# Eight-core hybrid encoder step: first head group reordered, and sample rows of V from unsplit weights on four column groups

## The chip, the cores and the metric

The kernel runs on all 8 cores of one Trainium2 chip. Each core takes one block of 128 prompt positions and the 16 positions of one sample sequence (144 "own" rows), and all 1024 prompt positions where keys and values need them. The metric is the device time of the slowest core in microseconds. Below, PE is TensorE, PEld its weight load, DVE is VectorE, ACT is ScalarE, POOL is GpSimd and SP is SyncE, which issues most transfers.

## What is computed

One layer over a prompt (1 x 1024 x 1024) and eight sample sequences (16 rows each, with cached keys and values). The input is RMS-normed and goes through one combined projection into four head groups: A (stick-breaking attention), C (differential attention), D (forgetting attention, with log forget gates from 4 further columns) and B (sliding-window attention with sinks, two key/value heads). The reference, cut to what matters here:

```python
xn = _rmsnorm(h, g_attn)
aq, ak, av, bq, bk, bv, cq, ck, cv, dq, dk, dv, dlogf = _project(xn, w_in, b_f)
a_out = _stick_breaking(aq, a_k, a_v, q_pos, k_pos)
c_out = _rmsnorm(_diff_attention(cq, c_k, c_v, q_pos, k_pos, lam, rel_bias), diff_gain) * (1.0 - lam_init)
f_cum = jnp.cumsum(lf_all, axis=1)
d_out = _forgetting_attention(dq, d_k, d_v, q_pos, k_pos, f_cum[:, -s:], f_cum)
o = jnp.concatenate([a_out, b_out, c_out, d_out], axis=-1)
h = h + o @ w_out
h = h + jnp.square(jax.nn.relu(_rmsnorm(h, g_mlp) @ w_up)) @ w_down
h = h + jax.nn.sigmoid(h @ w_ple_gate) * (p_l @ w_ple_proj)
```

The new keys and values of every group and the gates are outputs too.

## The kernel before

**Two phases.** The first phase computes projections and attention of the groups in the order A, C, D, B. The second (from L1640 on) is the output projection, the MLP and the gated embedding, a chain of matmuls of 144 columns that stream their weights through a second ring. The change touches the first phase only.

**The order of the work** is one list, `schedule()`, and every engine walks through it and does its own part of each step. So the list fixes the order on each engine's queue. `project(g)` lists the projections of a group: V (values, one step per tile of 128 rows, tile 8 is the 16 sample rows), W (a weight tile is split in a high and a low part), K (keys of feature half j, chunk n of 260 rows), Q (queries of the own rows). `merge` lays the attention steps of the group before between them, by ticks: each V, K, Q, PLE or HALF step is one tick. Attention steps are S (scores), X, XM, X2, X3 (the softmax or its kin on ACT and DVE), T (weights turned on PE) and O (weights by values). TAB is a table lookup at the start, F and FT turn sums of the gates into columns and rows, G makes the gates, CN and HN norm the heads of group C, PLE and HALF are projections that need no group B.

**Products.** Values and keys are made in three products of fp32r halves (`three`, L1099 to L1102): high x high, high x low, low x high, for each of 8 blocks of 128 features, so 24 products for a tile. A value tile has the rows of x as stationary operand (128 rows, or 16 for tile 8) and 256 weight columns as the moving one (260 in group D, whose last 4 are the gates). Group B computes 256 columns also in its value tiles 6 and 7, of which the last 128 are values. Queries are single fp32 products from unsplit weights (L1155); one fp32 product is two records in the trace.

**Banks.** Every projection writes one of two PSUM banks in turn: step n waits (`bank_free`) until step n - 2 has been read. Values are read by ACT (`values_out`), keys and queries by DVE (`keys_out`, `queries_out`).

**Group A at the start.** x comes in four chunks of 260 columns (`x_chunk`, L1447), each turned into x_hi by ACT (XS, L671) and x_lo by DVE (L823). The staging areas of the chunks are buffers that are free then; chunk 2's is the key buffer of group A, so no key of A is projected before all chunks are through. Values 0 and 1 run ahead in two halves of the features (`first_values`), then values 2 to 8, then keys and queries. The root mean squares come from rows of x that are loaded once more (`x_rows`, L1455, four row tiles in `work`) and squared in the SQ steps by ACT and POOL; rows 4 to 8 wait for the squares of four tiles earlier. R makes the reciprocal root as columns, RT turns it into rows with PE and DVE. Group A's keys, queries and values are written unscaled and scaled afterwards: keys and queries by DVE (L849, L853) at RT, values by POOL (L548, L549) at RT. Groups C, D, B are scaled when they are read out of the bank.

**SP's queue** loads the ring of four weight tiles (L1460, `tile_used` waits for the use of the tile four before) with the x chunks, rows and constants between the first of them: w_v, x chunk 0, w_v, x chunks 1 to 3, rows 0 to 3, constants, then w_k, rows 4 to 8, w_k, and so on. Chunk 3 waits until chunk 0 is through.

**Group D's scores** (L1249 to L1262) add for each head a product with the cumulated gates (L1259), in two halves of 512 columns, and for the second half a mask by a 512-column product with the rounded identity (L1262). POOL turns the mask of group A into that of D after A's last scores (`change_mask`). The slot mask of the first 512 columns already comes in row 64 of the picker's operand (POOL, FT step, L646 to L650).

Of the kernel before, what the change touches and what calls it, by code (L numbers as in the profile page):

```python
# [39 lines left out]
P = 128  # L40
# [78 lines left out]

def key_blocks(g):  # L120
    return (0,) if g == "B" else (0, 1)
# [44 lines left out]
def schedule():  # L166
    def project(g):
# [4 lines left out]
        if g == "A":  # L172

            out = [("TAB",), ("W", "v", g, 0), ("XS", 0, 0), ("W", "v", g, 1), ("XS", 0, 1), v[0], ("E", 0)]
            out += [v[1], ("XS", 1, 0), ("XS", 1, 1), ("E", 1), v[2], ("XS", 2, 0), ("E", 2), ("XS", 2, 1), v[3], ("E", 3), ("XS", 3, 0)]
            out += [v[4], ("E", 4), ("XS", 3, 1), v[5], ("E", 5), ("W", "k", g, 0), v[6], ("E", 6), v[7], ("SQ", 0), ("SQ", 1), ("E", 7), v[8], ("SQ", 2), ("SQ", 3), ("E", 8)]
            squares = [[("SQ", 4)], [("SQ", 5)], [("SQ", 6), ("SQ", 7)], []]
            for n, item in enumerate(k[0]):
                out += [item] + squares[n]
            out += [("W", "k", g, 1)] + q + [k[1][0], ("SQ", 8), ("R",), ("W", "v", nxt, 0), k[1][1], ("W", "v", nxt, 1), ("RT",)]  # L180
            return out + k[1][2:]
        elif g != "B":
            v = v[:2] + [("W", "k", g, 0)] + v[2:]
# [44 lines left out]
def encoder(nc, i, o):  # L228
    with ExitStack() as ctx:
# [5 lines left out]
        PROJ = numbered(s for s in SCHED if s[0] in ("V", "K", "Q", "TAB", "F", "FT", "O", "PLE", "HALF", "HN"))  # L235
# [50 lines left out]
        with ExitStack() as mem, ExitStack() as early:  # L286
# [21 lines left out]
            flat = [KT[1][:, :, :].rearrange("p a n -> p (a n)"), V[1][:, :, :].rearrange("p a n -> p (a n)")[:, 0:KD * CH], KT[0][:, :, :].rearrange("p a n -> p (a n)")]  # L308
# [39 lines left out]
            rstd = sb("x_rstd", [P, TOK], until=early)  # L348
            xsum, rcol = sb("x_squares_sums", [P, 9], until=early), sb("x_rstd_columns", [P, 9], until=early)
# [8 lines left out]
            x_in, x_rest = [sem(f"x_chunk_in{c}") for c in range(4)], sem("x_first_chunk_second_half_in")  # L358
# [23 lines left out]
            mask_set = sem("own_mask_changed")  # L382
# [110 lines left out]
            def keys_scaled(eng, g, j=0):  # L493

                evacuated(eng, first_key(g, j))
                if g == "A" and j == 0:
                    eng.wait_ge(k_scaled, 1)
# [3 lines left out]
            def pool_steps(pool, steps):  # L501
# [40 lines left out]
                def store_values(g):  # L542
                    x, at = BUF[g], (P if g == "B" else 0)
                    evacuated(pool, ("V", g, 8))
                    if g == "A":
                        pool.wait_ge(n_col, 1)
                        v, rest = V[x][:, 0:SLOTS, :], V[x][0:DEC_S, SLOTS, :]
                        nc.gpsimd.tensor_tensor(rest, rest, rcol[0:DEC_S, SLOTS:].broadcast_to((DEC_S, 2 * P)), ALU.mult).then_inc(v_scaled, 1)  # L548
                        nc.gpsimd.tensor_tensor(v, v, rcol[:, 0:SLOTS].unsqueeze(2).broadcast_to((P, SLOTS, 2 * P)), ALU.mult).then_inc(v_scaled, 1)  # L549
                        pool.wait_ge(v_scaled, 2)  # L550
# [20 lines left out]
                def finish_bias(g):  # L571
                    pool.wait_ge(bias_in[g], 80)
                    if g == "B":
                        pool.wait_ge(f_slots, 3)
# [29 lines left out]
                def change_mask():  # L604

                    pool.wait_ge(s_full, SCORES["A", SAMPLE - 1, 0] + 1)
                    pool.wait_ge(mask_in, 64)
                    nc.gpsimd.tensor_copy(mask[:, 3 * P:], own_masks[:, 1, :]).then_inc(mask_set, 1)

# [1175 lines left out]
```

## Time and profile before

| | |
|---|---|
| median of 3 runs | 437.49 us (437.08 to 439.67) |
| the profiled execution's own time | 438.66 us |
| its span on the slowest core (core 4) | 436.8 us |
| spans of the 8 cores | 429.7 to 436.8 us |
| PE busy in the span | 417.3 us (96%) |
| mean granted TensorE clock of core 4 | 0.980 of full speed |
| DVE, ACT, POOL busy | 39%, 29%, 14% |
| moved by DMA | 71.61 MB |

The span is from the first to the last instruction on the core; the rest of the execution's time (438.66 - 436.8 = 1.86 us) lies around it. A matmul record's duration is modelled and overlaps its neighbours; the distance between starts is what a product costs. A granted clock of 1.00 is 2.4 GHz, of 0.50 is 1.2 GHz.

### The profile page before, as it was taken

The numbers are of one execution on the slowest core, as the hardware profiler recorded it, in microseconds if no ns is written. First come the engines' busy times: TensorE is split into PE (matmuls) and PEld (weight loads), VectorE is DVE, ScalarE is ACT, GpSimd is POOL, SyncE is SP. The second block draws the span as 40 slices with busy tenths as digits, with TensorE's granted clock in tenths as the row PEclk, the third lists the DMA queues.
The fourth block names the chain that finished last, engine by engine and source line by source line (L and its number), as shares of the span: only waits on it lengthen the run. The fifth ranks groups of instructions, "written<-read, shape, count | busy, mean of one in ns | idle before, by whom it ended". The sixth has DMA issues, their size and how long they took to land.

```text
span 436.8 us, 8188 instructions; the slowest of 8 cores (429.7 to 436.8 us)
## 1 busy us (share of the span) xinstructions
PE 417.3 (96%) x3425; PEld 392.9 (90%) x3425; DVE 168.7 (39%) x352; ACT 125.7 (29%) x272; POOL 60.1 (14%) x77
## 2 busy tenths in 40 slices
PE   9899889699999999999999999999999999999992
PEld 8799889599899988889997778999999999999992
DVE  2665418364655348556434425441111100000035
ACT  2674303083731244415223435231111100000022
POOL 0004524400015100010064100000000000000032
PEclk9999989699999999999999999999999999999998
DMA  6992997411002501000540179887887837778501
GB/s 171 266 297 90 284 266 219 172 54 44 2 14 86 206 15 48 2 17 2 194 125 2 26 201 333 313 262 275 259 275 267 272 133 283 262 250 317 201 2 55
DMA packets 25925, 71.61 MB, mean 164 GB/s; under 512 B 3648, under 2 KB 9896, under 8 KB 25888
## 3 DMA queue, kind: packets, MB, share of 16 engines
q1 hardware_dynamic: 22528, 64.57, 44.9%
q0 software_dynamic: 2976, 6.22, 4.8%
q8 instruction: 28, 0.46, 0.5%
q10 hardware_dynamic: 384, 0.29, 0.2%
q14 instruction: 9, 0.07, 0.1%
HBM read 69.43 MB, written 3.32 MB: 167 GB/s over the span
## 4 chain that ended last, share of the span: by engine, by line
PE 79%; DMA 8%; DVE 5%; ACT 4%; SPq 2%; issue 1%; DVEq 0%; ACTq 0%
PE scores L1631 32%; PE projected L1100 9%; PE projected L1101 8%; PE projected L1102 8%; PE projected L1155 4%; PE scores L1249 4%; PE turned L1276 3%; DMA weight_ring<-w_k 3%; PE projected L1294 2%; DMA weight_ring<-w_q 2%; DMA keys_turned<-x_turned 2%; PE projected L1330 2%; PE scores L1652 2%; DVE keys_turned L849 1%; SPq L1455 1%; DMA work<-x_rows 1%
## 5 line engine op out<-in xcount | busy, mean ns | idle before, releaser
L1100 PE MATMUL projected<-w_values_hi,x_hi 128*128 128x256 f32 (+3 forms) x240 | 71.1, 296 | 6.4 <-DVE keys_turned L889 3.6
L1101 PE MATMUL projected<-w_values_lo,x_hi 128*128 128x256 f32 (+3 forms) x240 | 69.1, 288 | 0.0
L1102 PE MATMUL projected<-w_values_hi,x_lo 128*128 128x256 f32 (+3 forms) x240 | 69.1, 288 | 0.0
L1631 PE MATMUL scores<-h_times_gain,weight_ring 128*128 128x144 f32 x512 | 63.0, 286 | 0.0
L1631 PE MATMUL scores<-hidden,weight_ring 128*128 128x144 f32 x512 | 62.9, 286 | 0.0
L1631 PEld LDWEIGHTS scores<-h_times_gain,weight_ring 128*128 128x128 f32 x512 | 62.9, 190 | 0.0
L1631 PEld LDWEIGHTS scores<-hidden,weight_ring 128*128 128x128 f32 x512 | 62.8, 190 | 0.0
L1100 PE MATMUL projected<-x_hi,w_keys_hi 128*128 128x260 f32 x192 | 55.4, 289 | 0.1
L1102 PE MATMUL projected<-x_hi,w_keys_lo 128*128 128x260 f32 x192 | 54.2, 282 | 0.0
L1101 PE MATMUL projected<-x_lo,w_keys_hi 128*128 128x260 f32 x192 | 54.2, 282 | 0.0
L1100 PEld LDWEIGHTS projected<-w_values_hi,x_hi 128*128 128x128 f32 (+1 forms) x240 | 44.0, 183 | 10.6 <-issue 4.7
L1101 PEld LDWEIGHTS projected<-w_values_lo,x_hi 128*128 128x128 f32 (+1 forms) x240 | 44.1, 184 | 0.8
L1102 PEld LDWEIGHTS projected<-w_values_hi,x_lo 128*128 128x128 f32 (+1 forms) x240 | 44.1, 184 | 0.7
L1100 PEld LDWEIGHTS projected<-x_hi,w_keys_hi 128*128 128x128 f32 x192 | 36.1, 188 | 0.5 <-issue 0.2
L1101 PEld LDWEIGHTS projected<-x_lo,w_keys_hi 128*128 128x128 f32 x192 | 36.2, 188 | 0.0
L1102 PEld LDWEIGHTS projected<-x_hi,w_keys_lo 128*128 128x128 f32 x192 | 36.1, 188 | 0.0
L1505 POOL TENSOR_SCALAR x_own<-h_times_gain,gain_columns 128x144 f32<-128x144 f32 x8 | 5.5, 688 | 181.7 <-DVE h_times_gain L1600 181.7
L1589 DVE SCALAR_TENSOR_TENSOR hidden_relu<-scores,rms 128x144 f32<-128x144 f32 x32 | 9.7, 307 | 47.9 <-PE scores L1631 47.9
L1593 DVE TENSOR_TENSOR h_turned<-scores,h_turned 128x144 f32<-128x144 f32 x8 | 2.5, 308 | 60.3 <-PE scores L1631 60.3
L1530 ACT ACTIVATE hidden<-hidden_relu 128x144 f32<-128x144 f32 x32 | 10.1, 322 | 47.6 <-DVE hidden_relu L1589 47.6
L1533 ACT ACTIVATE x_own<-scores 128x144 f32<-128x144 f32 x8 | 2.3, 290 | 74.4 <-PE scores L1631 74.4
L1155 PE MATMUL projected<-x_own_normed,weight_ring 128*128 128x144 f32 x128 | 18.7, 307 | 3.3 <-DMA weight_ring<-w_q 3.3
(245 smaller groups left out, 582.8 us busy)
## 6 DMA issues: line engine op xcount, KB each, us to landing
weight_ring<-w_up SPq DMA_DIRECT2D x32, 512.0 KB, 4.9
weight_ring<-w_down SPq DMA_DIRECT2D x32, 512.0 KB, 4.7
weight_ring<-w_v SPq DMA_DIRECT2D x8, 512.0 KB, 5.2
work<-x_rows SPq DMA_DIRECT2D x8, 512.0 KB, 10.2
weight_ring<-w_q SPq DMA_DIRECT2D x8, 512.0 KB, 5.6
weight_ring<-w_out SPq DMA_DIRECT2D x8, 512.0 KB, 11.0
weight_ring<-w_ple_gate SPq DMA_DIRECT2D x8, 512.0 KB, 5.9
weight_ring<-w_k SPq DMA_DIRECT2D x6, 512.0 KB, 7.9
```

What stands on the lines that cost most here:

```text
L1100: nc.tensor.matmul(out, ah, bh, start=first, stop=False)
L1101: nc.tensor.matmul(out, ah, bl, start=False, stop=False)
L1102: return nc.tensor.matmul(out, al, bh, start=False, stop=last)
L1155: last = nc.tensor.matmul(bank(step)[:, 0:OWN], ring[:, t % RING, k * P:k * P + P], xown[:, k, :], start=k == 0, stop=k == KD - 1)
L1249: last = nc.tensor.matmul(scores_of(g, y, m)[:, cols], QT[x][rows, y // 2, 0:P], KT[x][rows, y // 2, cols], start=True, stop=g == "C", ski ...
L1276: last = nc.tensor.transpose(tb[0:hi - lo, y * P:(y + 1) * P], probs(g, u)[:, lo:hi], ident)
L1294: last = nc.tensor.matmul(bank(step)[HD * half:HD * half + HD, 0:P], V[x][:, SLOTS - nb + y, at:at + HD], PT[:, half, first:first + P], st ...
L1330: last = nc.tensor.matmul(bank(step)[:, 0:OWN], w[:, at:at + P], oT[:, k, :], start=n == 0, stop=n == 3)
L1530: nc.scalar.activation(hid[:, f, :], up[:, f % 4, :], ACT.Square).then_inc(hid_done, 1)
L1589: nc.vector.scalar_tensor_tensor(up[:, f % 4, :], product_bank(("up", f)), 0.0, r[:, 0, :], ALU.max, ALU.mult).then_inc(product_read(("up" ...
L1631: last = nc.tensor.matmul(product_bank(step), w[:, (k % KD) * P:(k % KD) * P + P], operand[:, k, :], start=k == 0, stop=k == blocks - 1)
L1652: last = nc.tensor.matmul(product_bank(step), w[:, at:at + P], oT[:, k, :], start=n == 0, stop=n == 3)
```

## The change

1. Group A: keys of feature half 0 are projected between the values, chunk by chunk. Chunk 2 of x is staged in `work` and not in A's key buffer; the rows of x then wait until chunk 2 is through (`x_lo` at 24). w_k comes before chunk 1, chunk 1 in two halves. Values 2 and 3 run in halves as 0 and 1 did. Rows 4 to 8 are asked for behind both w_q tiles.
2. Scaling of A: keys of half 0 and queries in a step AS 0 after key chunk 2 of half 1, the other keys in AS 1, by DVE; the values tile by tile on ACT (nine small multiplications at AS 0) and no longer on POOL.
3. Sample rows of the values of C, D, B: tile 8 comes first, as single fp32 products of own rows (32 of them, the last 16 are the sample's) by the unsplit tile in the ring. Feature block k goes to column group k modulo 4, so four partial sums lie in four bands of 32 partitions. ACT copies them, and a step VS adds them by one fp32 product with a picker (128 x 16); VS is a projection step with a bank and a read by ACT of its own, behind value tile 0. Neither tile 8 nor VS counts as a tick, so the attention steps shift by one item. The ring's tile stays in use until tile 8 is through.
4. Group B's value tiles compute 128 columns, not 256.
5. Group D's scores: the slot mask for columns 512 to 895 comes in row 64 of the picker's operand too, and only the own block's mask (128 columns) is added by a product of its own. `change_mask` goes; POOL's FT step has four operations for three.

The diff, cut to its core:

```diff
+def sample_values(g):
+    return ("V", g, 8) if g == "A" else ("VS", g)
+def last_values(g):
+    return ("V", g, 8 if g == "A" else 7)
...
-            out = [("TAB",), ("W", "v", g, 0), ("XS", 0, 0), ("W", "v", g, 1), ("XS", 0, 1), v[0], ("E", 0)]
-            out += [v[1], ("XS", 1, 0), ("XS", 1, 1), ("E", 1), v[2], ("XS", 2, 0), ("E", 2), ("XS", 2, 1), v[3], ("E", 3), ("XS", 3, 0)]
-            out += [v[4], ("E", 4), ("XS", 3, 1), v[5], ("E", 5), ("W", "k", g, 0), v[6], ("E", 6), v[7], ("SQ", 0), ("SQ", 1), ("E", 7), v[8], ("SQ", 2), ("SQ", 3), ("E", 8)]
...
+            out = [("TAB",), ("W", "v", g, 0), ("XS", 0, 0), ("W", "v", g, 1), ("XS", 0, 1), v[0], v[1], ("W", "k", g, 0), ("E", 0), ("E", 1)]
+            out += [("XS", 1, 0), k[0][0], ("XS", 1, 1), v[2], v[3], ("E", 2), ("E", 3), ("XS", 2, 0), k[0][1], ("XS", 2, 1)]
+            out += v_out(4) + [("XS", 3, 0), ("XS", 3, 1)] + v_out(5) + [k[0][2], ("SQ", 0), ("SQ", 1)]
+            out += v_out(6) + [("SQ", 2), ("SQ", 3)] + v_out(7, 8) + [("SQ", 4), k[0][3], ("SQ", 5), ("W", "k", g, 1), q[0], ("SQ", 6), q[1], ("SQ", 7)]
+            out += [k[1][0], ("SQ", 8), ("R",), ("W", "v", nxt, 0), k[1][1], ("W", "v", nxt, 1), ("RT",), k[1][2], ("AS", 0), k[1][3], ("AS", 1)]
+            return out
+        v = v[-1:] + v[:1] + [("VS", g)] + v[1:-1]
+        if g != "B":
+            v = v[:4] + [("W", "k", g, 0)] + v[4:]
...
-                if item[0] not in ("V", "K", "Q", "PLE", "HALF"):
+                if item[0] not in ("V", "K", "Q", "PLE", "HALF") or item[0] == "V" and item[2] == 8:
...
+                if name == "w_v" and at > 1:
+                    eng.wait_ge(p_full, PROJ["V", GROUPS[at // 2], 8] + 1)
...
+                        pool.wait_ge(f_slots, 1)
+                        nc.gpsimd.tensor_copy(fcum[1][64:65, 0:3 * P], mask[64:65, 0:3 * P]).then_inc(f_slots, 1)
...
+                    if t == 8 and step != sample_values(g):
+                        w = slice(P if g == "B" else 0, 2 * P + (4 if g == "D" else 0))
+                        nc.scalar.copy(vpart[:, w], bank(step)[:, w]).then_inc(read_sem(step), 1)
+                        return
...
+                def scale_first_values():
+                    act.wait_ge(n_col, 1)
+                    for t in range(SLOTS + 1):
+                        evacuated(act, ("V", "A", t))
+                        rows = P if t < SLOTS else DEC_S
+                        nc.scalar.mul(V[BUF["A"]][0:rows, t, :], V[BUF["A"]][0:rows, t, :], rcol[0:rows, t:t + 1]).then_inc(v_scaled, 1)
...
+                def sample_parts(step):
+                    g, out = step[1], bank(step)
+                    bank_free(step)
+                    pe.wait_ge(x_own, 1)
+                    pe.wait_ge(wf_in, 16)
+                    at = P if g == "B" else 0
+                    for k in range(KD):
+                        t = TILES.index(("w_v", 2 * GROUPS.index(g) + k // 4, True))
+                        pe.wait_ge(w_in[t % RING], 16 * (t // RING + 1))
+                        rows, x = slice(32 * (k % 4), 32 * (k % 4) + 32), xown[:, k, OWN - 32:]
+                        first = k % 4 * 2 * P
+                        last = nc.tensor.matmul(out[rows, at:2 * P], x, ring[:, t % RING, first + at:first + 2 * P], start=k < 4, stop=k >= 4, skip_group_check=True)
+                        if g == "D":
+                            last = nc.tensor.matmul(out[rows, 2 * P:2 * P + 4], x, wf[:, k, :], start=False, stop=k >= 4, skip_group_check=True)
+                    last.then_inc(p_full, 1)
+                def sum_sample_parts(step):
+                    g = step[1]
+                    bank_free(step)
+                    pe.wait_ge(rounded, 1)
+                    evacuated(pe, ("V", g, 8))
+                    w = slice(P if g == "B" else 0, 2 * P + (4 if g == "D" else 0))
+                    nc.tensor.matmul(bank(step)[0:DEC_S, w], vpick[:, :], vpart[:, w], start=True, stop=True).then_inc(p_full, 1)
...
-                    pe.wait_ge(x_lo, KD * 4)
+                    pe.wait_ge(x_lo, KD * (n + 1) if g == "A" and j == 0 else KD * 4)
...
+                            last = nc.tensor.matmul(out[:, OWN0:SEQ], ident_r[:, :], own_masks[:, 1, :], start=False, stop=True, skip_group_check=True)
...
                         elif n == 1:
                             x_chunk(0, (4, KD))
-                            for c in range(1, 4):
+                        elif n == 2:
+                            x_chunk(1, (0, 4))
+                            x_chunk(1, (4, KD))
+                            for c in (2, 3):
                                 x_chunk(c, (0, KD))
+                        elif n == 3:
+                            sp.wait_ge(x_lo, KD * 3)
```

## Rows read from the trace of the kernel before

**Rows 1.** The page, busy time of PE: us, share, instructions.
```profile
PE 417.3 (96%) x3425; PEld 392.9 (90%) x3425; DVE 168.7 (39%) x352; ACT 125.7 (29%) x272; POOL 60.1 (14%) x77
```

**Rows 2.** Windows: PE, PEld, DVE, ACT, POOL busy, granted clock, DMA share, GB/s.
```profile
20.00:25.00 5.00, 4.98 (x29) 5.00 (x30) 3.68 (x10) 3.96 (x11) 0.00 (x0) 0.66 0.85 254
...
55.00:60.00 5.00, 3.56 (x20) 3.59 (x21) 0.80 (x2) 0.29 (x2) 2.76 (x5) 0.77 1.04 254
...
75.00:80.00 5.00, 1.35 (x10) 1.14 (x10) 5.00 (x6) 0.00 (x0) 3.46 (x4) 0.82 0.74 218
80.00:85.00 5.00, 5.00 (x24) 4.91 (x24) 0.00 (x0) 0.00 (x0) 0.92 (x2) 0.50 0.50 198
```

**Rows 3.** Waits of PE: us in total, times, longest.
```profile
PE projected L1100 <- DVE keys_turned L889: 3.6, 1, 3.6
PE projected L1155 <- DMA weight_ring<-w_q: 3.3, 1, 3.3
PE projected L1100 <- issue: 1.9, 1, 1.9
```

**Rows 4.** Timeline of ACT and DVE in group A: start, duration.
```profile
18.89 3.33 ACT L671 ACTIVATE x_hi<-values,gain_columns 128x260 fp32r<-128x260 f32 x8 [1.78 <-DMA values<-x_turned]
...
37.27 1.05 ACT L706 CAST w_keys_hi<-weight_ring 128x1024 fp32r<-128x1024 f32 x1 [3.76 <-DMA weight_ring<-w_k]
...
72.56 5.69 DVE L849 TENSOR_TENSOR keys_turned<-keys_turned,x_rstd 128x1040 f32<-128x1040 f32 x1
```

**Rows 5.** Timeline of PE, start of group C and first scores of A.
```profile
79.72 0.58 PE L1100 MATMUL projected<-w_values_hi,x_hi 128*128 128x256 f32 x1 [3.65 <-DVE keys_turned L889]
...
85.10 1.99 PE L1249 MATMUL scores<-keys_turned,queries_turned 64*128 64x512 f32 x8
...
87.82 0.39 PE L1262 MATMUL scores<-key_masks,identity_rounded 128*128 128x512 f32 x1
88.05 0.28 PE L1100 MATMUL projected<-w_values_hi,x_hi 128*128 128x256 f32 x1
...
94.51 0.39 PE L1100 MATMUL projected<-w_values_hi,x_hi 128*128 128x256 f32 x1 [0.64 <-ACT values L720]
```

**Rows 6.** Timeline of PE: eight fp32 products of 128 columns.
```profile
67.85 1.95 PE L1096 MATMUL turned<-constants_in_sbuf,x_rstd_columns 128*128 128x128 f32 x16
```

**Rows 7.** Timeline of ACT behind those scores.
```profile
87.78 1.03 ACT L740 ACTIVATE work<-scores 128x1024 f32<-128x1024 f32 x1 [2.10 <-PE scores L1262]
...
94.00 0.46 ACT L720 ACTIVATE values<-projected,x_rstd_columns 128x256 f32<-128x256 f32 x1
```

**Rows 8.** Timeline of PE: first and last of the 24 products of C's tile 8.
```profile
115.64 0.28 PE L1100 MATMUL projected<-w_values_hi,x_hi 128*16 128x256 f32 x1
...
118.30 0.28 PE L1102 MATMUL projected<-w_values_hi,x_lo 128*16 128x256 f32 x1
```

**Rows 9.** Chain that ended last: products in column groups, start and length.
```profile
110.88 1.90 PE projected L1294 x32
...
128.10 0.59 PE scores L1225 x8
```

**Rows 10.** Weight loads by form: busy, mean ns of one.
```profile
L1294 PEld LDWEIGHTS projected<-weights_turned,values 128*64 128x64 f32 x208 | 11.2, 137 | 1.9 <-issue 1.1
...
L1100 PEld LDWEIGHTS projected<-x_hi,w_values_hi 128*128 128x128 f32 x8 | 1.5, 188 | 0.0
```

**Rows 11.** Timeline of group D's gates, on PE, ACT and DVE.
```profile
181.95 1.03 PE L1276 MATMUL turned<-constants_in_sbuf,work 128*128 128x128 f32 x8
...
185.06 1.05 ACT L775 COPY weights_turned<-turned 128x512 f32<-128x512 f32 x2
...
189.25 0.42 DVE L932 TENSOR_TENSOR_SCAN gate_log_sums_before<-gate_log_masked 128x7 f32<-128x7 f32 x4
```

**Rows 12.** Timeline of the gate rows (FT), on PE and DVE.
```profile
225.09 0.49 PE L1187 MATMUL projected<-constants_in_sbuf,fcum_columns_sample 128*4 128x128 f32 x3
...
227.44 0.54 DVE L1061 SCALAR_TENSOR_TENSOR w_keys_lo<-projected,w_keys_lo 4x384 fp32r<-4x384 f32 x1
```

More of the change, by code:

```diff
@@ L628, in pool_steps @@
                             table_store()
[L629 to L632 removed]
+                    elif kind == "AS":
+                        new_keys("A", step[1])
+                        if step[1] == 1:
+                            store_keys("A")
+                            store_values("A")
+                    elif kind == "K" and step[1] != "A" and step == first_key(step[1], step[2]):
                         new_keys(step[1], step[2])
@@ L635, in pool_steps @@
                             store_keys(step[1])
-                    elif kind == "V" and step[2] == 8 and step[1] != "A":
+                    elif step[0:1] == ("V",) and step == last_values(step[1]) and step[1] != "A":
                         store_values(step[1])
@@ L656, in pool_steps @@
                         finish_bias("B")
-                    elif kind == "X" and step[2] == SAMPLE and step[1] == "A":
-                        change_mask()
                     elif kind == "CN":
@@ L666, in x_high @@
                 def x_high(c, half):
-                    act.wait_ge(x_rest if c == 0 and half else x_in[c], 16)
+                    act.wait_ge(x_rest[c] if c < 2 and half else x_in[c], 16)
                     if c == 0:
@@ L791, in act_steps @@
                         values_out(("V", "A", step[1]))
+                    elif step == ("AS", 0):
+                        scale_first_values()
                     elif kind == "G":
@@ L1041, in dve_steps @@
                         rstd_rows()
+                    elif kind == "AS":
+                        scale_first_keys(step[1])
                     elif kind == "W":
@@ L1102, in three, with first_values @@
                     return nc.tensor.matmul(out, al, bh, start=False, stop=last)
-                def first_values():
-                    for t in range(2):
-                        bank_free(("V", "A", t))
+                def first_values(t0):
+                    c = t0 // 2
                     for half in range(2):
-                        for t in range(2):
+                        for t in range(t0, t0 + 2):
+                            if half == 0:
+                                bank_free(("V", "A", t))
                             cols = slice(t * P, t * P + P)
                             for k in range(4 * half, 4 * half + 4):
-                                pe.wait_ge(x_lo, k + 1)
+                                pe.wait_ge(x_lo, KD * c + k + 1)
                                 if k % 4 == 0:
@@ L1341, in pe_steps @@
                         turn_rstd()
-                    elif step == ("V", "A", 0):
-                        first_values()
+                    elif kind == "V" and step[1] == "A" and step[2] < 4:
+                        if step[2] % 2 == 0:
+                            first_values(step[2])
+                    elif kind == "V" and step[2] == 8 and step[1] != "A":
+                        sample_parts(step)
                     elif kind == "V":
-                        if step != ("V", "A", 1):
-                            values(step)
+                        values(step)
+                    elif kind == "VS":
+                        sum_sample_parts(step)
                     elif kind == "K":
```

92 lines of the change are left out of this document (40 added, 52 removed).

## Prediction, made before the changed kernel was run

> **What bounds the kernel now.** The page first: PE is busy 417.3 of 436.8 us [rows 1], so only two things can shorten the run: less work on PE, or fewer stretches in which PE waits or runs at its lower clock. The windows show where those are: the granted clock is 0.66, 0.77, 0.82 and 0.50 in four windows, all before 85 us [rows 2]. Then PE's waits: 1.9 us for x chunk 1, 3.3 us for a w_q tile, 3.65 us for DVE at the start of group C [rows 3]. After 85 us PE hardly waits until the second phase, which the change doesn't touch. In the windows a clock c costs about 5 x (1 - c): 1.7 + 1.15 + 0.9 + 2.5 = 6.2 us. With the waits, 8.8 us, that makes some 15 us as the ceiling of what a better order of group A can give.
>
> **Group A's new order.** Why PE waited: chunk 1's halves came through ACT at 18.89, w_k only at 37.27 because two megabytes of rows stood before it in SP's queue, and DVE's scaling of the keys took 5.69 us beside POOL's scaling of the values, in front of the read of a key bank [rows 4]. In the new order:
> - Values 0 and 1 end near 17.9 as now. The next work, keys of chunk 0, needs only w_k, which now stands between chunk 0 and chunk 1. Chunk 1 whole (1.06 MB) took the 5.2 us up to 18.9, so half a megabyte of w_k lands near 16.3; ACT's copy of 1.05 [rows 4] and DVE's subtraction, about as long, behind it give 18.6. PE waits 0.7 us where it waited 1.9 and then ran at half clock.
> - From there values 2 to 8 take 7 x 2.83 us (two tiles of 24 products lie between 88.05 and the wait that ends at 94.51, so 0.118 us a product [rows 5]), eight key chunks of 260 columns 8 x 2.88, queries 3.9 (16 fp32 products of 144 columns; at the rate of rows 6 they would be 4.2), the rows of the root 1.95 [rows 6]. I followed chunk by chunk: each next item has its x about 1 us ahead or more (chunk 2's halves are through DVE at 30.0 and 32.3, values 4 want them at 30.1 and 31.5; chunk 3 is through at 37.5, values 6 want it at 38.7).
> - The row tiles of x start at 32.3, when chunk 2 is through. With constants and two w_q tiles they are some 5.8 MB, 23 us at the windows' 254 GB/s. The last square is then near 56, the root, which waits on DVE behind a key chunk's read, near 58.7, and PE asks for it at 60.5. A small wait stays: keys of half 1 need the split of w_k, which on DVE stands behind a sum of squares, 0.8 us.
> - DVE's 5.69 us become about 1.3, because POOL no longer runs beside them, and no bank's read stands behind them for long. ACT's nine multiplications (at most 9 x 0.46 = 4.1 us, the read of a tile from a bank in rows 7) lie in the time in which ACT has nothing to do.
>
> Sum: 18.6 + 19.8 + 23.0 + 3.9 + 1.95 + 0.8, then tile 8 of C 1.1, tile 0 of C 2.83 and 0.2 of gaps between steps: A's first scores start at 72.2, against 85.10 [rows 5]. **12.9 us earlier.** Ends: 14 (no wait left), and 8 (the root 5 us late).
>
> **What group C gives back.** ACT's queue has both heads' three passes (X) right behind the scores: from 87.78 to 94.00, and only then the read of tile 1's bank [rows 7]. Now the list has V8, V0, S, X, X, VS, V1, V2. VS writes a bank that ACT reads behind both X steps, and V2 needs that bank. So PE does S (2.95 us), VS 0.5 and V1 2.83 to 6.3 us after the start of S, and waits until 9.5: 3.2 us where it waited 0.64. At 94.51 no lower clock followed the 0.64 us; behind the 3.65 us at 79.72 came 5.3 us at half clock [rows 2, 5]. I take 2.0 us for it (ends 0 and 2.6). From S to the start of V3: 9.4 us now, 9.5 + 2.83 + 2.0 = 14.3 then, **+4.9**.
>
> The Trainium skill (TensorEngine Tiling (Array Packing), section PSUM Bottleneck) states that tiling speeds up TensorE but not the evacuation of PSUM, which may become the bottleneck. It speaks against this change; in this trace the evacuation is short (0.46 us) and what hurts is only its place in ACT's queue. By the Trainium skill's rule alone groups D and B, which also gain a second read for the sample rows, would show a like wait, some 2.8 us each more than I count; in their places ACT has nothing long in front of that read.
>
> **Sample rows of the values.** Tile 8 took 24 products, 115.64 to 118.42, 2.8 us, in C, D and B each [rows 8]. The new form isn't in the trace. Nearest: fp32 products in two column groups, 32 records in 1.90 us, 59 ns for 128 columns, against 107 without groups; and 8 records of 272 columns in 0.59 us on tiles of 32 columns, where one after another they would take 8 x 0.23 = 1.8 [rows 9]. So column groups do overlap. Sixteen records of 256 columns at 213 ns each, four at once: 0.85, with start and end 1.1 us (ends 0.9 and 3.4, one after another). VS: two records, 0.5. In D sixteen more short records, 0.5. In B 128 columns: 0.9 and 0.3. **C: -2.8** here (its 1.1 and 0.5 are counted above). D: -2.9 + 1.6 + 0.5 = -0.8. B: -2.8 + 1.2 = -1.6.
>
> **Group B's narrow tiles** (48 products). Half the columns look like half the time, but the weight load decides: 188 ns for 128 columns and 137 for 64 [rows 10], so 53 ns for 64 columns more, 107 for 128. A product with 128 stationary rows can hardly follow the last in under 107 ns, whatever it streams; now it is 118. Best case -0.5 us for both tiles. The other end: eight fp32 products of 128 columns took 16 records, 0.235 us a product [rows 6]; if the narrow fp32r form runs at that rate, it is 48 x 0.117 = +5.6. The row that it is nearest to is the same fp32r form at 256 columns; I take **-0.3**.
>
> **Group D's masks.** Four 512-column products at 0.23 us (87.82 to 88.05) [rows 5] become 128-column ones at 0.11 (or 0.235): **-0.5** (0). The vanished wait for POOL's mask cost nothing. POOL's FT step stays near 3 us, due well before the scores.
>
> **New waits in D and B.** Tile 8 also covered two chains.
> - Gates: on ACT they come behind two copies that end at 186.1, then three small passes, then DVE's scans, which took a microsecond more [rows 11]. Tile 8's own read is gone from that chain, so they are done near 187.8. PE's tile 7 ended at 181.95, transposes at 182.8, and with tile 8 gone keys 0 end at 185.6: F waits 2.1 us. Clock behind it 1.5 (ends 0 and 1.7). **+3.5**.
> - FT: its bank is free 2.5 us after PE's last transpose (225.5 to 228.0) [rows 12]. One key chunk less stands between: tile 8's 0.9 us, then value tile 6 of B wants the bank. **+1.5**, no clock loss taken (0 to 1).
>
> **Sum.** -12.9 + 4.9 - 2.8 - 0.8 + 3.5 - 1.6 + 1.5 - 0.3 - 0.5 = -9.0. Profiled execution: 438.66 - 9.0 = 429.7. The median of the runs is 1.2 lower than that execution, so 437.5 - 9.0 = **428.5 us**.
>
> **Rivals.**
> 1. The narrow fp32r products run at the fp32 rate. For: no fp32r row under 256 columns exists. Against: the cost per column does not rise from 512 (0.23 us) to 256 (0.118). Then +5.6, the masks' 0.5 and B's 0.3 are gone: 434.9. Chance 0.18.
> 2. The new stalls cost less (clock stays, gates in time): -2.0 - 1.5 - 1.0: 424. For: 0.64 us idle left the clock alone. Against: 1.9 and more did not. Chance 0.15.
> 3. The root comes 5 us late because row tiles wait for squares one by one. For: the last five are gated so already. Against: they now have the queue to themselves. 433.5. Chance 0.10.
> 4. Column groups don't overlap for 128-deep products with four streams (the change doesn't do what it says): +2.3, +2.3, +0.8: 434. Against: the overlap in [rows 9]. Chance 0.05.
> 5. The other side: the clock falls at every new stall, also at the two of 0.7 and 0.8 us in A. Price 2.6 us at each of five places, 13 instead of the 3.5 that I counted: 438.0, and from about 9 us on nothing is left of the gain. Against: the products behind 94.51. Chance 0.07.
>
> My own case has 0.45, with a range of its own of 425 to 432. From 423.5 to 436.5 all is covered but rival 5 and the tails. A measurement of this kernel can tell about 1%, 4.4 us: faster by more (under 433.1) are my case, rival 2, half of 3, a third of 1 and 4: 0.72. Slower by more (over 441.9): 0.05. The rest 0.23.
>
> **What would show it.** PE's first scores near 72 us, no wait over 1 us before; DVE's key scaling under 1.5 us; a wait of about 3 us before C's tile 2, released by ACT's read, with half clock behind it; tile 8 as 16 records in about 1.1 us; F waiting about 2 us for DVE's scans; B's value tiles at 107 to 118 ns a product. A product spacing of 0.21 us or more there is rival 1; sixteen records in over 3 us rival 4. The forecast is wrong if the first scores don't start before 77, or if the second phase gets another length than now.

## The result, and the profile after

The changed kernel took 443.4 us (median of 6 runs, 441.7 to 444.8), the kernel before 437.3 beside it (436.6 to 439.7). The ratio is 1.012, interval 1.009 to 1.016: slower by some 5.4 us by that ratio, where I had forecast 9 us faster. Ratios here compare executions in which no core was held at a lower clock throughout; where that can't be had (e5, e6, e8: one die ran near 0.93 in every execution, the kernel before too) cores 4 to 7 are compared, and in six of the eight executions of e11 two or more cores ran so, which its ratio leaves out.

The page of the changed kernel, span and busy time of each engine (answers to [rows 1]):

```profile
span 440.9 us, 8219 instructions; the slowest of 8 cores (435.2 to 440.9 us)
...
PE 419.3 (95%) x3423; PEld 392.2 (89%) x3423; DVE 164.0 (37%) x353; ACT 129.7 (29%) x284; POOL 53.7 (12%) x75
```

Less work, and yet PE is busy 2 us longer: products at the lower clock count double. Its waits, us in total, times, longest (answer to [rows 3]):

```profile
PE projected L1126 <- DVE queries_turned L919: 3.8, 1, 3.8
PE projected L1126 <- ACT values L729: 2.7, 1, 2.7
PE projected L1227 <- DVE gate_log_sums_before L956: 2.0, 1, 2.0
PE projected L1126 <- DVE w_keys_lo L1087: 1.9, 1, 1.9
```

All four stood in the prediction: those at C's tile 2, F and FT at about their size, the first, 3.8 us at the keys of half 1 in group A, at 0.8. The windows (answer to [rows 2]; core 0, the slowest; busy of PE, PEld, DVE, ACT, POOL, then granted clock, DMA share, GB/s) show what followed each:

```profile
20.00:25.00 5.00, 5.00 (x44) 5.00 (x44) 2.75 (x7) 1.81 (x5) 0.00 (x0) 1.00 0.90 289
...
55.00:60.00 5.00, 2.74 (x12) 2.74 (x13) 3.55 (x4) 0.27 (x2) 4.99 (x8) 0.54 0.65 174
60.00:65.00 5.00, 5.00 (x36) 5.00 (x35) 0.74 (x4) 1.75 (x5) 1.79 (x4) 0.77 1.03 276
...
85.00:90.00 5.00, 3.09 (x14) 3.09 (x15) 4.97 (x4) 3.12 (x5) 0.00 (x0) 0.62 0.44 152
90.00:95.00 5.00, 5.00 (x33) 5.00 (x32) 4.06 (x3) 1.43 (x2) 1.08 (x2) 0.70 0.53 178
...
185.00:190.00 5.00, 5.00 (x24) 4.91 (x24) 2.53 (x7) 0.00 (x0) 0.39 (x1) 0.52 0.01 2
190.00:195.00 5.00, 5.00 (x40) 3.53 (x41) 1.60 (x3) 0.00 (x0) 0.00 (x0) 0.80 0.01 3
...
225.00:230.00 5.00, 3.12 (x36) 2.87 (x24) 1.74 (x3) 1.30 (x4) 4.71 (x10) 0.95 0.70 224
230.00:235.00 5.00, 5.00 (x24) 4.47 (x23) 0.00 (x0) 0.73 (x2) 1.62 (x2) 0.50 0.38 143
235.00:240.00 5.00, 5.00 (x15) 2.37 (x15) 0.00 (x0) 0.37 (x1) 3.58 (x4) 0.52 0.05 15
```

Early group A is what it should be: clock 1.00 in 20 to 25 where it was 0.66. On this core products ran at half clock (1.2 GHz) behind each of the four waits: for 5 to 6.5 us right behind the first three, and for 10 us behind the shortest, where it began 2.4 us after the wait had ended. Half of each such time is lost: some 2.5, 2.9, 3.2 and 5.2 us. The other cores differ. Behind the 2.69 us in C, which all eight have, cores 2 and 5 kept full clock; their next stage took 25.5 us, against 26.8 to 28.3 in the others. Core 1 kept it behind the wait in A. Behind the waits in D and B it fell in all eight. The timeline of PE (start, duration, line, form) at those places:

```profile
57.26 0.59 PE L1126 MATMUL projected<-x_hi,w_keys_hi 128*128 128x260 f32 x1 [3.85 <-DVE queries_turned L919]
...
73.48 1.07 PE L1174 MATMUL projected<-weight_ring,x_own_normed 128*32 128x256 f32 x16
...
77.50 1.99 PE L1300 MATMUL scores<-keys_turned,queries_turned 64*128 64x512 f32 x8
...
86.91 0.58 PE L1126 MATMUL projected<-w_values_hi,x_hi 128*128 128x256 f32 x1 [2.69 <-ACT values L729]
...
184.84 0.39 PE L1227 MATMUL projected<-gate_log_sums_before,ones 128*128 128x44 f32 x2 [2.03 <-DVE gate_log_sums_before L956]
...
227.13 0.33 PE L1126 MATMUL projected<-w_values_hi,x_hi 128*128 128x128 f32 x1 [1.88 <-DVE w_keys_lo L1087]
...
228.19 0.28 PE L1126 MATMUL projected<-w_values_hi,x_hi 128*128 128x128 f32 x1
...
228.53 0.28 PE L1126 MATMUL projected<-w_values_hi,x_hi 128*128 128x128 f32 x1
...
230.83 0.48 PE L1126 MATMUL projected<-w_values_hi,x_hi 128*128 128x128 f32 x1
...
236.15 3.77 PE L1300 MATMUL scores<-keys_turned,queries_turned 64*128 64x512 f32 x8
```

The sixteen records of tile 8 take 1.07 us (1.1 was forecast). Three narrow products take 0.34 us; over eighteen of them it is 0.112 each (107 to 118 ns forecast). The scores at 236.15 take 3.77 us; the same at full clock take 1.99. In group A, the timelines of POOL and DVE show why the keys of half 1 came late, and that the keys' scaling did what was forecast (1.23 us, 5.69 in [rows 4]):

```profile
51.49 1.89 POOL L537 TENSOR_TENSOR work<-work 128x1024 f32<-128x1024 f32 x1 [7.74 <-DMA work<-x_rows]
54.02 1.89 POOL L537 TENSOR_TENSOR work<-work 128x1024 f32<-128x1024 f32 x1 [0.63 <-DMA work<-x_rows]
...
53.42 1.22 DVE L850 TENSOR_REDUCE x_squares_sums<-work 128x1 f32<-128x1024 f32 x1 [3.46 <-POOL work L537]
54.56 2.43 DVE L902 TENSOR_TENSOR w_keys_lo<-weight_ring,w_keys_hi 128x1024 fp32r<-128x1024 f32 x1
56.91 0.51 DVE L919 TENSOR_SCALAR queries_turned<-projected 128x144 f32<-128x144 f32 x2
...
71.14 1.23 DVE L871 TENSOR_TENSOR keys_turned<-keys_turned,x_rstd 128x1040 f32<-128x1040 f32 x1
```

DVE stood 3.46 us for POOL's square of a row tile, for which POOL itself had waited 7.74 us until the rows landed. Only behind that sum came w_k's subtraction, beside another square of POOL's (54.02 to 55.91), and behind it the queries' reads, for whose banks PE waited.

The starts of three scores split the span into stages. Medians over the cores, each from the line of the first 64x512 product of A's head 0, A's head 2, D's head 0 and D's head 2, and from the core's span; for the kernel before they are from its cores' own lines, of which [rows 5] has core 4's first:

```
us                    A starts   to A2   to D0   to D2   to the end
kernel before           81.6      22.7   123.4    12.0     193.6
changed kernel          77.9      26.9   129.2    13.2     191.5
e9_a_order_only         76.4      22.7   123.0    11.0     193.3
e10_a_order_mended      70.3      23.1   123.0    11.0     193.3
e11, cores 2 to 7       72.2      22.7   120.7    11.5     191.4
```

The change gains 3.7 us up to A's scores and gives back 4.2 in C, and then 5.8 between A's head 2 and D's first scores. The last two columns are read together, since B's items stand at other places of them. The second phase kept its length (158.0 us from its first product on core 2, before and after).

### The profile page after: what moved, and what is told of

Its sections match the earlier page's. It is cut to its first block, busy times and chain, and to the rows that moved or that the text cites. A ratio compares the mean times of both kernels' runs of the same rounds, so it can differ in the third digit from the quotient of the medians.

```text
span 440.9 us, 8219 instructions; the slowest of 8 cores (435.2 to 440.9 us)
## 1 busy us (share of the span) xinstructions
PE 419.3 (95%) x3423; PEld 392.2 (89%) x3423; DVE 164.0 (37%) x353; ACT 129.7 (29%) x284; POOL 53.7 (12%) x75
## 4 chain that ended last, share of the span: by engine, by line
PE 84%; DMA 6%; DVE 4%; ACT 3%; POOL 1%; issue 1%; SPq 0%; DVEq 0%; ACTq 0%
PE scores L1693 32%; PE projected L1126 11%; PE projected L1128 10%; PE projected L1127 10%; PE scores L1300 4%; DMA work<-x_rows 4%; PE projected L1347 3%; PE turned L1328 3%; DMA keys_turned<-x_turned 3%; PE projected L1208 2%; PE projected L1383 2%; PE scores L1714 2%; PE projected L1371 1%; POOL work L537 1%; PE projected L1358 1%
## 5 line engine op out<-in xcount | busy, mean ns | idle before, releaser
L1126 PE MATMUL projected<-w_values_hi,x_hi 128*128 128x256 f32 (+3 forms) x216 | 65.0, 301 | 5.6 <-ACT values L729 2.7
L1127 PE MATMUL projected<-w_values_lo,x_hi 128*128 128x256 f32 (+3 forms) x216 | 63.1, 292 | 0.0
L1128 PE MATMUL projected<-w_values_hi,x_lo 128*128 128x256 f32 (+3 forms) x216 | 63.1, 292 | 0.0
L1126 PE MATMUL projected<-x_hi,w_keys_hi 128*128 128x260 f32 x192 | 57.7, 301 | 3.8 <-DVE queries_turned L919 3.8
L1128 PE MATMUL projected<-x_hi,w_keys_lo 128*128 128x260 f32 x192 | 56.3, 293 | 0.0
L1127 PE MATMUL projected<-x_lo,w_keys_hi 128*128 128x260 f32 x192 | 56.3, 293 | 0.0
L1126 PEld LDWEIGHTS projected<-x_hi,w_keys_hi 128*128 128x128 f32 x192 | 38.4, 200 | 4.5 <-DVE queries_turned L919 4.1
L1127 PEld LDWEIGHTS projected<-x_lo,w_keys_hi 128*128 128x128 f32 x192 | 38.5, 200 | 0.0
L1128 PEld LDWEIGHTS projected<-x_hi,w_keys_lo 128*128 128x128 f32 x192 | 38.3, 200 | 0.0
L913 DVE TENSOR_TENSOR keys_turned<-projected,x_rstd 128x260 f32<-128x260 f32 (+1 forms) x19 | 8.1, 428 | 27.4 <-PE projected L1128 27.4
```

The costliest lines, as they stand in the source:

```text
L1126: nc.tensor.matmul(out, ah, bh, start=first, stop=False)
L1127: nc.tensor.matmul(out, ah, bl, start=False, stop=False)
L1128: return nc.tensor.matmul(out, al, bh, start=False, stop=last)
```

## The experiments

Theory: the work terms are right, and the loss is waits with half clock behind them, each removable by moving one step. Rivals are in the expectations. The kernel before took 435.18 us beside e1 to e4, 450.97 beside e5, e6 and e8, and 436.71 beside e9 to e11.

**B's narrow tiles or the wait at FT?** Three kernels. e1_b_wide is the changed kernel with B's tiles 6 and 7 at 256 columns:

```diff
-                    at = P if g == "B" else 0
+                    at = 0
```

> The changed kernel with group B's value tiles 6 and 7 at 256 columns again (products of 128 by 256; the columns below 128 are computed and not read). Theory N: the narrow products, which stream 128 columns in 112 ns, keep the array so little busy that the clock falls to half from the middle of tile 6 and stays there for 10.4 us; without them it stays at full speed there and the time falls by about 5 us, to some 438. Theory W: the 1.9 us wait for the bank of FT is what drops the clock; then half clock comes there all the same, and the time is that of the changed kernel, 443.

e2_b_order keeps them narrow and puts other items between FT and the bank that it frees:

```diff
-        v = v[-1:] + v[:1] + [("VS", g)] + v[1:-1]
+        v = v[:1] + v[-1:] + v[1:-1] + [("VS", g)] if g == "B" else v[-1:] + v[:1] + [("VS", g)] + v[1:-1]
```

> The changed kernel with group B's values in the order 6, 8, 7, VS, so that value tile 6 and the sample rows stand between FT and the next use of its bank; the narrow products stay. Theory W: no wait of 1.9 us, so no half clock behind it; 443 - 1.9 - 5.2 = 436. Theory N: the wait goes, the half clock stays: 441.5.

e3_before_narrow is the kernel before with only the narrow tiles 6 and 7 of B:

```diff
+                    at = P if g == "B" and t < SLOTS else 0
...
-                        last = three(bank(step)[0:hi - lo, 0:w], xh[:, k, lo:hi], xl[:, k, lo:hi], wvh[:, k, 0:w], wvl[:, k, 0:w], k == 0, k == KD - 1)
+                        last = three(bank(step)[0:hi - lo, at:w], xh[:, k, lo:hi], xl[:, k, lo:hi], wvh[:, k, at:w], wvl[:, k, at:w], k == 0, k == KD - 1)
```

> The kernel before with nothing but group B's value tiles 6 and 7 at 128 columns. There is no wait in front of them. Theory N: the clock falls to half behind them, for 5 to 10 us: 2.5 to 5 us slower, 440 to 442.5. Theory W: 112 for 118 ns a product in 48 products, 0.3 us faster, which can't be told from none: 437.

Measured: e1 438.6 us, ratio 1.006 (1.004 to 1.008); e2 436.8, 1.004 (1.001 to 1.006); e3 435.15, 1.001 (0.998 to 1.003). e1's windows (core 5, the slowest) have the wait in 220 to 225 and no lower clock behind it, but another wait at 235, for POOL's square of the heads, which is needed right behind D's scores and there stood behind POOL's addition of B's bias:

```profile
220.00:225.00 5.00, 3.12 (x41) 2.39 (x37) 1.93 (x4) 1.58 (x4) 4.69 (x9) 1.00 0.41 108
225.00:230.00 5.00, 4.87 (x41) 4.45 (x40) 0.00 (x0) 0.68 (x2) 2.59 (x4) 1.00 0.93 267
...
235.00:240.00 5.00, 4.26 (x20) 4.18 (x21) 0.96 (x2) 2.63 (x6) 3.50 (x5) 0.66 0.04 15
```

Its waits name both:

```profile
PE projected L1389 <- POOL work L603: 2.1, 1, 2.1
...
PE projected L1126 <- DVE w_keys_lo L1087: 1.9, 1, 1.9
```

e2, narrow and without that wait, keeps full clock:

```profile
225.00:230.00 5.00, 4.02 (x40) 3.34 (x34) 0.00 (x0) 0.77 (x3) 4.14 (x6) 1.00 0.88 324
230.00:235.00 5.00, 3.69 (x19) 1.99 (x16) 2.72 (x3) 1.89 (x3) 2.12 (x2) 1.00 0.01 3
```

It isn't free of waits. Two shorter ones are new, at D's scores, which now start earlier, and behind them:

```profile
229.11 1.13 PE L1300 MATMUL scores<-keys_turned,queries_turned 64*128 64x512 f32 x4 [0.98 <-POOL w_keys_lo L656]
...
234.62 0.39 PE L1126 MATMUL projected<-x_hi,w_values_hi 128*128 128x272 f32 x1 [1.31 <-DVE work L1105]
```

So e2 waits about as long as the changed kernel does there, in two pieces, and what it gained up to D's head 2 (137.6 us from A's head 2 against 142.3 by medians, 4.6) is the clock.

Neither theory holds alone. Counted over cores: with the wait and narrow tiles behind it, two or three windows in 215 to 240 at 0.50 to 0.97 in all 8 cores of the changed kernel, all 8 of e4 and 6 of the 8 undisturbed ones of e5 and e6; with the wait and wide tiles (e1) a shorter dip in 2 of 8; with narrow tiles and no such wait (e2, e3, e9, e10) in none of 32. The 10 us need both, and even then they don't come every time (two cores of e5). The width of what follows doesn't decide alone: F's wait of 2.03 us has 260-column products behind it, and the clock fell there in all 8 cores of the changed kernel. As for the size that was forecast for the narrow tiles alone (-0.3), the column to D0 of e3 is 123.07 against 123.39.

**C's bank read behind the passes of A.** e4_vs_ahead puts VS directly behind tile 0, ahead of the scores, so that ACT reads its bank before the passes:

```diff
                 if item[0] not in ("V", "K", "Q", "PLE", "HALF") or item[0] == "V" and item[2] == 8:
                     continue
+                if items and items[0][0] == "VS":
+                    out.append(items.pop(0))
```

> The changed kernel with the VS step (the sum of the sample rows' parts) directly behind value tile 0, ahead of the attention steps of that tick, so that ACT reads its bank before the six passes of A's first heads. Theory: the wait of 2.7 us before C's tile 2 shrinks to some 0.6 and the 5 us at half clock behind it go: -2.1 - 2.5 = 4.6 us less than the changed kernel, 438.5. Rival: the wait only moves to tile 3, whose bank is read behind the same passes, and the clock still falls: under 1.5 us less.

Measured 438.78 us, ratio 1.007 (1.004 to 1.009). Its waits and windows:

```profile
PE projected L1128 <- ACT values L731: 0.6, 1, 0.6
```

```profile
85.00:90.00 5.00, 4.35 (x37) 4.15 (x36) 4.93 (x4) 4.84 (x7) 0.00 (x0) 1.00 0.38 153
90.00:95.00 5.00, 5.00 (x46) 5.00 (x44) 4.93 (x4) 1.29 (x2) 2.73 (x5) 1.00 0.60 204
...
225.00:230.00 5.00, 5.00 (x24) 4.47 (x23) 0.00 (x0) 0.72 (x2) 3.28 (x3) 0.50 0.07 20
230.00:235.00 5.00, 5.00 (x16) 2.67 (x15) 0.00 (x0) 0.37 (x1) 1.46 (x3) 0.50 0.04 15
```

The stage to A2 is 22.7 us as in the kernel before, 4.2 less than in the changed one; the ratio moved by 0.0056, 2.4 us with an uncertainty of about 2, where 4.6 was expected. The half clock in B is untouched.

**F.** e5_f_later, the changed kernel with F one key chunk later:

```diff
-        out = v + ([("G",)] if g == "D" else []) + k[0][:1]
+        out = v + ([("G",)] if g == "D" else []) + k[0][:2]
         out += [("F",)] if g == "D" else []
-        out += k[0][1:]
+        out += k[0][2:]
```

> The changed kernel with one thing altered: in group D the gate product F stands behind two key chunks instead of one, so that the logarithms' sums are ready for it. Theory (a wait of 2 us costs itself and as much again in half clock): the wait of 2.03 us at F and the half clock behind it (windows 185-195 at 0.52 and 0.80) are gone together, D's stretch is 3.9 us shorter, and the ratio to the kernel before falls from 1.012 to about 1.003. Rival (TensorE waits elsewhere for the same logarithms, at FT or at the scores of D): the wait moves behind F, the ratio stays at 1.008 to 1.012. A third way (the clock falls there whatever TensorE waits for): no wait and yet a granted clock under 0.9 in 185-195, ratio 1.008.

Measured on cores 4 to 7: the median span 430.2 us, the kernel before beside it also 430.2. Windows of core 4:

```profile
185.00:190.00 5.00, 4.92 (x46) 4.61 (x42) 2.02 (x7) 0.00 (x0) 0.00 (x0) 1.00 0.00 0
190.00:195.00 5.00, 5.00 (x45) 5.00 (x42) 3.84 (x8) 3.79 (x7) 0.19 (x1) 1.00 0.02 5
```

No wait for the gates moved behind F. From A's head 2 to D's first scores cores 6 and 7, with the half clock in B, took 125.2 and 125.1 us against 129.2: 4.0 us, as the theory has it. Cores 4 and 5 had the same wait of 1.88 us at FT and kept full clock; they took 122.4, 2.7 less. Up to D's head 2 it is 138.5 us in cores 6 and 7 and 134.0 in core 5: the half clock alone cost 4.6 us there. Core 4 gave 1.7 of it back, because POOL's square of the heads was not ready so early:

```profile
229.39 0.72 PE L1389 MATMUL projected<-work,ones_in_two_blocks 128*128 128x288 f32 x2 [1.94 <-POOL work L603]
```

**A's keys of half 1.** e6_wk_early, the changed kernel with w_k's second split ahead of two sums:

```diff
-v_out(7, 8) + [("SQ", 4), k[0][3], ("SQ", 5), ("W", "k", g, 1), q[0], ("SQ", 6), q[1], ("SQ", 7)]
+v_out(7, 8) + [k[0][3], ("W", "k", g, 1), ("SQ", 4), q[0], ("SQ", 5), ("SQ", 6), q[1], ("SQ", 7)]
```

> The changed kernel with one thing altered: in group A the split of w_k for half 1 stands on DVE ahead of the squares' sums of row tiles 4 and 5, and not behind them. Theory (the wait of 3.85 us at K half 1 comes from the order on DVE's queue, where a sum stood behind a square of POOL and the subtraction behind that ran beside POOL at 2.43 us): the wait is under 0.5 us, the clock stays 1.00 in 55-65, S of A's first head starts near 72 as I had forecast for the change (77.5 without this edit), and the ratio falls by 5.3/437 = 0.012, to about 1.000. Rival (A's path ends at the root of the squares' sums, which this edit makes later): the wait at K half 1 is gone, but the scores of A still start after 75, with a wait for the scaled keys in front of them; ratio 1.006 or more.

Measured on cores 4 to 7: A's scores start at 70.6 to 72.5 us, core 4 (forecast for the change: 72.2):

```profile
72.33 1.99 PE L1300 MATMUL scores<-keys_turned,queries_turned 64*128 64x512 f32 x8
```

and the clock is 1.00 from 50 to 65. That part of the theory holds. The spans (median 432.4 us) stayed 2.2 above those of the kernel before beside it, so that the ratio of 1.000 was not reached. The stage to A2 (27.1) and the one to D0 (129.0) stayed as in the changed kernel; the changed kernel itself was not run there, so the gain can't be put against it.

**All four together.** e8_all_narrow has the edits of e2, e4, e5 and e6.

> The changed kernel with four reorderings and no other edit: B's sample row product two tiles later, VS one step earlier in C and D, F one key chunk later, and w_k's second split ahead of two sums of squares. Theory (the change is slower by the sum of its stalls and the half clock behind each, nothing else): no wait of TensorE over 1 us in groups A, D and B, granted clock 0.95 or more from 40 to 245, and the time is the changed kernel's less 5.3 (A), 2 to 4 (C), 3.9 (D) and 4 to 5 (B), that is 15 to 18 us less: ratio to the kernel before 0.97 to 0.98. Rival (later stages were waiting for something else all along, as with B's wide tiles where POOL's square of the heads took over): at least two of the four gains are given back by new waits and the ratio is 0.99 or more.

Measured 442.52 us against 450.97. On cores 4 to 7 the median span is 419.0 against 430.2, a quotient of 0.974, in the expected range. Two of these cores have one wait left, with a clock of 0.66 in 220 to 225 (core 6 1.73 us, core 4 the one below); in the other two it is under 0.5 and the clock stays at 1.00:

```profile
221.37 1.30 PE L1391 MATMUL projected<-work,ones_in_two_blocks 128*128 128x288 f32 x2 [1.88 <-POOL work L605]
```

**Each half of the change by itself.** e9_a_order_only is the changed kernel without its sample-row part (cut):

```diff
 def sample_values(g):
-    return ("V", g, 8) if g == "A" else ("VS", g)
+    return ("V", g, 8)
...
-        v = v[-1:] + v[:1] + [("VS", g)] + v[1:-1]
         if g != "B":
-            v = v[:4] + [("W", "k", g, 0)] + v[4:]
+            v = v[:2] + [("W", "k", g, 0)] + v[2:]
...
-                    elif kind == "V" and step[2] == 8 and step[1] != "A":
-                        sample_parts(step)
```

> The kernel before with the new order of group A, the narrow value tiles of B and D's masks, but without the sample-row part: tile 8 of C, D and B from the split weights in its old place, no product VS, no copy of parts, the old order of the value tiles. Theory (three of the four stalls come from the sample-row part, one from A's order): the wait of about 3.8 us at K half 1 of group A stays, with half clock behind it; the waits at C's V2 (2.7), at F (2.0) and at FT (1.9) are gone or under 0.5, and the clock is 1.00 from 180 to 245. Then A gives about 3 to 5 us on the median core and nothing is lost later: ratio 0.985 to 0.995. Rival (A's start is paid back in the next stage whatever stands there, because the scores of A only come earlier into C's DMAs and reads): scores of A start near 77 and those of D near the 231 of the kernel before; ratio 0.998 or more.

e10_a_order_mended adds e6's edit to it.

> As the run before this one, and w_k's second split stands ahead of two sums of squares on DVE. Theory: the wait at K half 1 goes with its half clock, 5 to 6 us less than without it: ratio 0.972 to 0.985, scores of A's first head near 72. Rival (the sums of squares, now later, hold up the root and the scaled keys): a new wait before A's scores takes back half or more; ratio above 0.985.

Measured: e9 429.85 us, ratio 0.984 (0.981 to 0.988), just past the edge of what was expected; e10 426.64, 0.977 (0.973 to 0.981). Waits of e9 on core 4; those at F and FT don't occur:

```profile
PE projected L1123 <- DVE queries_turned L916: 5.6, 1, 5.6
...
PE projected L1123 <- ACT values L726: 0.6, 1, 0.6
```

So everything but the sample rows was worth 6.8 us, with the stall in A still in it (0.97 us in core 0, none in core 7, 3.3 us or more in the others). Of that the order of A has 5.2 by the medians, D's masks and B's narrow tiles the rest. The sample rows made it 12.2 worse (1.0123 - 0.9844 = 0.028 of 437). e10's step was 3.3 us where I expected 5 to 6: the start of A fell by 6.1, but in four of the eight cores ACT's passes now came into the landing of the bias rows, and PE waited 1.25 to 3.5 us for ACT in C. The timeline of ACT on core 6, the slowest:

```profile
75.41 1.03 ACT L753 ACTIVATE work<-scores 128x1024 f32<-128x1024 f32 x1 [5.18 <-DMA bias_rows<-weights_turned]
```

**A fifth move.** e11_all_bias is e8 with

```diff
-                    elif kind == "V" and step == ("V", "B", 6):
-                        finish_bias("B")
                     elif kind == "CN":
+                        pool.wait_ge(f_slots, 4)
                         square_heads()
+                        pool.wait_ge(h_sq, 1)
+                        finish_bias("B")
```

> The changed kernel with its four reorderings (B's sample row product two tiles later, VS one step earlier, F one key chunk later, w_k's second split ahead of two sums) and a fifth: POOL adds B's bias after it has squared the heads and not before. The run with four showed on cores 4 to 7 spans of 418 to 422 against a kernel before of 426 to 435 and one wait left, 1.9 us before the sums of head squares, for POOL, which had stood 2.5 us for the bias's DMA and then 2.4 in the addition. Theory: that wait falls under 0.7, the granted clock is 1.00 on all cores in 215 to 250, and the time is 2 to 4 us less than with four (by the worst core): ratio 0.965 to 0.975. Rival (the bias is then late for B's first maps, or the chain of the heads' norm was on the path in another place): the wait moves behind it, ratio 0.975 to 0.985, as with four.

Measured: 420.7 and 420.8 us in two executions, ratio 0.964 (0.960 to 0.968), just past the edge of what was expected; no wait over 1.8 us (that one in the second phase) and all windows in 215 to 250 at 1.00 on cores 2 to 7 of the profiled execution, whose spans are 418.1 to 419.0. Its cores 0 and 1 stood at 0.81 from about 125 to 284 us, so full clock on all cores was not reached, and the median of all eight executions is 440.1. No run here shows what sets that off. e10 is therefore the version that beat both kernels in every execution.

## Why the prediction was wrong

- **Group A's new order, -12.9: 9.2 us too much by medians.** A starts 3.7 us earlier (77.9 against 81.6); from the latest core to the latest it is 5.9 (79.2 against 85.1). Three of eight cores start before 77, the time that I had named as the sign. The step that failed is "a small wait stays: keys of half 1 need the split of w_k, which on DVE stands behind a sum of squares, 0.8 us". The place and the cause were right. The size left out that the sum itself waits for POOL and for rows still in flight (3.46 us), that the subtraction takes 2.43 us beside POOL, and the half clock behind 3.85 us (2.5 us). With the one step moved, A starts at 72.3 (e6), by median at 70.3 (e10, without C's tile 8 ahead of it) and at 72.2 (e11, with it), the time that was forecast. That is 5.7 of the 9.2 us. The rest of the working stands: full clock in 20 to 25, DVE's scaling 1.23 us. The other 3.5 are in what I compared with: [rows 5] is core 4, the latest of cores that start A anywhere from 78.0 to 85.1. I never looked at the others.
- **What group C gives back, +4.9:** measured +4.2 by medians, with the wait at 2.69 (3.2 forecast) and released by ACT's read, and half clock behind it in six of eight cores. The Trainium skill (TensorEngine Tiling (Array Packing), section PSUM Bottleneck) says the copy out of PSUM may become the bottleneck once tiling speeds the products up. C's wait is one for a copy out of PSUM, as the page warns, but for its place in ACT's queue and not its length: e4, which moved only the place, took it away. D and B show no such wait for the reads of their sample rows: theirs were released by DVE's scans and by its read of the gate rows.
- **Sample rows, parts 1.1, VS 0.5:** 1.07 and 0.6. Rival 4 is out, by the sixteen records. e11 against e10 has the whole of it with its waits gone: the median core's span is 418.4 against 420.9 over all executions, -2.5, where my work terms make -2.8 + 1.6 - 0.8 - 1.6 = -3.6. Behind A's head 2 the traces have -3.6, and the terms -5.2. So most of the saving is there, and 1 to 1.6 us of it isn't; what holds that back was not looked for.
- **B's narrow tiles -0.3, D's masks -0.5:** 0.112 us a product, so rival 1 is out, and -0.3 in e3's column to D0. (The weight loads in [rows 10] differ by 51 ns, not by the 53 that I wrote; it changes nothing.) From D0 to D2 e9 gained 1.0.
- **F, +3.5:** wait 2.03 (2.1 forecast), and 4.0 by e5.
- **FT, "+1.5, no clock loss taken (0 to 1)": the step that failed most.** The wait was 1.88 and 10 us at half clock followed, 5.2 us, through the narrow products and D's scores. I had taken loss of clock at the other new waits and none at this, for no reason that a row gave, and gave it an end of 1 where my own figure for a stall was 2.0 to 2.6.

From A's head 2 to the end I had -1.0 and it was +4.9. These 5.9 us and the 9.2 of A, less 0.7 in C, are the whole miss: 14.4 us between -9.0 and +5.4. Rival 5 had the right mechanism with the wrong places: the clock didn't fall at short waits (0.6 to 1 us, and 1.3 to 1.4 in e2), but on most cores at the four long ones; its price of 2.6 us was half of what FT's cost. The range's upper end, 436.5, left that case out at a chance of 0.07.

The sample rows as the change had them cost 12.2 us, though the edits saved most of the work that they should. Tile 8 had been cover: for the scans in D, for FT's bank in B. In C it was no cover that went but a step that came, VS, whose bank ACT reads only behind its passes. What is shown by e2, e4, e5, e9 and e11 is that the loss lies in those three places. Left open: why the same wait before the same products lowers the clock on some cores and not on others (C in the changed kernel, FT in e5), and how far the gains of the single edits (3.8 and 2.4 us by ratios, 4.0 and about 6 by stages) add up to the 16 us between the changed kernel and e8, which were measured on other chips and other cores.

## What to carry to other kernels

When a change takes work off the bound engine, list what that work covered, and where a new step's read stands in each engine's queue, and move each consumer past the next product; only then is the saving real (here five moves made 0.964 of 1.012, in two executions). Price each new wait of about 2 us or more at itself plus its half clock (2.5 to 3.2 us here behind the first three, about 5 behind the fourth), and look at what runs behind it. Sum from the stage's lines on all cores, not from the slowest alone.

## What the hardware showed that I had not expected

- Half clock behind a wait of 1.9 us lasted 10 us in the changed kernel when 128-column products followed, and in 6 of 8 cores did not come when 256-column ones did (e1). The narrow products at half clock took 0.213 us each, no less than the 256-column ones in C at half clock, so the weight load that seems to bound them slows with the clock too.
- DVE's subtraction of 128x1024 took 2.43 us beside POOL's square and 1.23 without (core 4 of e6). The Trainium skill (GPSIMD Engine Reference, section 1. Specifications) names contention between POOL and DVE instructions with two SBUF inputs, and this subtraction has two: the trace agrees. The subtraction took 1.20 us longer, of the 1.35 us in which POOL's square ran beside it (54.56 to 55.91).
